# A hybrid encoder block: first query tile mixed into the key/value head, squares summed over features, and key halves copied by GpSimd's transfers

**Profile.** The page is one execution under the profiler, slowest core; times in us unless marked ns, Lnnn a source line. Parts: engine busy times, 40 slices in busy tenths (PEclk is TensorE's granted clock), DMA queues, the critical chain, the costliest instruction groups (busy, mean ns, idle before and its releaser), DMA issues.

```text
span 342.8 us, 4196 instructions; the slowest of 8 cores (340.5 to 342.8 us)
## 1 busy us (share of the span) xinstructions
PE 332.8 (97%) x1596; PEld 276.1 (81%) x1596; DVE 208.2 (61%) x341; ACT 162.4 (47%) x290; POOL 52.9 (15%) x49
## 2 busy tenths in 40 slices
PE   7899999999999999999999999999999999999992
PEld 4787888889898998988788888888888888888881
DVE  3589567766788989986645535353535353712444
ACT  3594497345778978876533131313232232412222
POOL 1072111000206347164600000000000000000010
PEclk9999999999999999999999999999999999999997
DMA  7982222223010221203384351323232332340023
GB/s 190 272 279 69 115 73 115 67 77 110 8 44 19 64 70 61 71 20 90 107 240 166 115 184 61 125 65 120 70 116 77 109 100 85 118 129 0 32 93 122
DMA packets 12213, 34.67 MB, mean 101 GB/s; under 512 B 2336, under 2 KB 2848, under 8 KB 12192
## 3 DMA queue, kind: packets, MB, share of 16 engines
q1 hardware_dynamic: 11904, 34.12, 31.2%
q10 hardware_dynamic: 288, 0.27, 0.2%
HBM read 32.29 MB, written 2.10 MB: 100 GB/s over the span
## 4 chain that ended last, share of the span: by engine, by line
PE 87%; DMA 3%; DVE 3%; issue 2%; ACT 2%; SPq 1%; POOLq 0%; POOL 0%; ACTq 0%
PE bank L1061 25%; PE bank L1063 25%; PE bank L1062 25%; DMA arena_f<-in_x_t 3%; PE bank L1170 3%; DVE h_lo L729 2%; PE bank L1155 2%; PE bank L1157 2%; PE bank L1183 2%; PE bank L1182 2%; ACT h_hi L492 1%; SPq L307 0%; ACT u L504 0%; SPq L311 0%; DVE w_lo L723 0%
## 5 line engine op out<-in xcount | busy, mean ns | idle before, releaser
L1061 PE MATMUL bank<-h_hi,w_hi 128*128 128x512 f32 (+1 forms) x288 | 107.8, 374 | 0.4 <-DVE w_lo L723 0.4
L1063 PE MATMUL bank<-h_hi,w_lo 128*128 128x512 f32 (+1 forms) x288 | 106.7, 370 | 0.0
L1062 PE MATMUL bank<-h_lo,w_hi 128*128 128x512 f32 (+1 forms) x288 | 106.7, 370 | 0.0
L723 DVE TENSOR_TENSOR w_lo<-raw,w_hi 128x1024 fp32r<-128x1024 f32 (+1 forms) x52 | 61.7, 1194 | 47.3 <-ACT w_hi L487 47.3
L1061 PEld LDWEIGHTS bank<-h_hi,w_hi 128*128 128x128 f32 x288 | 54.3, 188 | 10.0 <-DVE w_lo L723 0.8
L1063 PEld LDWEIGHTS bank<-h_hi,w_lo 128*128 128x128 f32 x288 | 54.3, 189 | 9.9
L1062 PEld LDWEIGHTS bank<-h_lo,w_hi 128*128 128x128 f32 x288 | 54.3, 189 | 9.3
L487 ACT ACTIVATE w_hi<-raw 128x1024 fp32r<-128x1024 f32 (+1 forms) x52 | 50.9, 989 | 14.7 <-PE bank L1063 14.6
L590 ACT ACTIVATE arena_f<-arena_f 128x512 f32<-128x512 f32 x16 | 10.1, 632 | 45.5 <-DVE arena_f L824 45.5
L824 DVE TENSOR_TENSOR arena_f<-bank,rstd_row 128x512 f32<-128x512 f32 x26 | 17.8, 686 | 17.6 <-PE bank L1063 17.6
L474 POOL TENSOR_TENSOR y_rstd<-y_ms,minus_half 128x1 f32<-128x1 f32 x4 | 2.2, 550 | 165.0 <-DVE y_ms L960 165.0
(11 more groups left out here) (144 smaller groups left out, 511.4 us busy)
## 6 DMA issues: line engine op xcount, KB each, us to landing
raw<-in_w_in SPq DMA_DIRECT2D x32, 512.0 KB, 3.7
raw<-in_w_ab SPq DMA_DIRECT2D x8, 512.0 KB, 3.8
raw<-in_w_out SPq DMA_DIRECT2D x8, 512.0 KB, 3.7
arena_f<-in_x_t SPq DMA_DIRECT2D x8, 384.0 KB, 11.0
arena_f<-in_x SPq DMA_DIRECT2D x4, 512.0 KB, 5.0
out<-arena_f SPq DMA_DIRECT2D x6, 256.0 KB, 2.2
raw<-in_w_in SPq DMA_DIRECT2D x4, 256.0 KB, 5.8
g_final<-in_final_g SPq DMA_DIRECT2D x1, 512.0 KB, 7.0
```

The costliest lines, as they stand in the source:

```text
L723: nc.vector.tensor_tensor(w_lo[:, w % SPLITS, 0:n], raw[:, w % RAWS, 0:n], w_hi[:, w % SPLITS, 0:n].bitcast(F32), ALU.subtract).then_inc(s ...
L1061: nc.tensor.matmul(dst, a[0], b[0], start=start, stop=False)
L1062: nc.tensor.matmul(dst, a[0], b[1], start=False, stop=False)
L1063: return nc.tensor.matmul(dst, a[1], b[0], start=False, stop=stop)
```

**Starting point.**

| what | value |
|---|---|
| time before, median of 3 runs | 345.78 us (344.8 to 345.79) |
| the profiled execution's own time | 344.56 us |
| its span on the slowest core | 342.8 us (cores: 340.5 to 342.8) |
| TensorE matmul busy | 332.8 us, 97% |
| VectorE, ScalarE, GpSimd busy | 208.2, 162.4, 52.9 us |
| TensorE's share of the chain that ended last | 87% |
| granted TensorE clock, mean of each core | 0.990 to 0.998 |

**Reference program.**

```python
def rms_norm(x, g):
    xf = x * lax.rsqrt(jnp.mean(x * x, axis=-1, keepdims=True) + EPS)
    return xf * g
...
        h = rms_norm(x, norm_g[l])                       # x: 4096 x 1024, float32
        proj = jnp.einsum('bsd,de->bse', h, w_in[l])     # 1024 -> 4352 columns
        q, k, v, z_a, u_b, z_b, g_a, g_b = jnp.split(proj, offsets, axis=-1)
        attn = windowed_gqa(q, k, v, attn_sink[l]) * jax.nn.silu(z_a)   # 8 query heads, 2 key heads, 64 wide
        y_a = jnp.einsum('bsc,cd->bsd', attn, w_branch_a[l])
        pool = multiscale_pool(u_b, pool_w[l], pool_scale[l]) * jax.nn.silu(z_b)
        y_b = jnp.einsum('bsc,cd->bsd', pool, w_branch_b[l])
        merged = jax.nn.sigmoid(g_a) * y_a + jax.nn.sigmoid(g_b) * y_b
        x = x + jnp.einsum('bsd,de->bse', merged, w_out[l])
    return rms_norm(x, final_norm_g)
```

**Patch.** The weights of three tiles instead of two are loaded and split in pieces: key and value in quarters, the first query tile in halves, in a new order among the input's chunks. The first query tile's matmuls are mixed in between those of keys and values. The reduction of the squares stands behind four chunks of the second query tile instead of one, and the turn of the scale behind the first chunk of the third. On ScalarE the distance penalties of the eight heads (`scale_distances`) come ahead of `sum_hi`. The fourth weight tile and those behind it are loaded once all ten pieces are split. ScalarE writes each key head's high part into its own 64 rows only, and the copy of high and low parts into the other 64 rows, ScalarE's work before, is four transfers issued by GpSimd. The small constants come packed in one transfer and the final gain later, and the opening matmuls on the identity are three of 512 columns instead of two of 512 and two of 128.

```diff
-EARLY = 2
-CONSTANTS_AT = INDEX[("q", 3)]
-HALF = D // 2
+EARLY = 3
+EARLY_PIECES = (("k", 0), ("v", 0), ("q", 0), ("k", 1), ("v", 1), ("k", 2), ("v", 2), ("q", 1), ("k", 3), ("v", 3))
+EARLY_TILE = {"k": 0, "v": 1, "q": 2}
+EARLY_CHUNKS = {"k": 2, "v": 2, "q": 4}
+CONSTANTS_AT = INDEX[("za", 0)]
+FINAL_GAIN_AT = INDEX[("u", 1)]
...
         def split_count(w):
 
-            return EARLY + w + 1
+            return len(EARLY_PIECES) + max(w - EARLY + 1, 0)
 
         def raw_count(w):
 
-            return 16 * (w // RAWS + 1 - (w % RAWS < EARLY))
-
-        def early(w, half):
-            cols = slice(half * HALF, (half + 1) * HALF)
+            return 16 * (w // RAWS)
...
+            def load_final_gain():
+                sp.dma_start(g_final[:, :], final_g.to_broadcast([P, D])).then_inc(final_in, 16)
+
+
+            load_early(("k", 0))
+            load_input(0)
+            load_early(("v", 0))
+            load_input(1)
+            load_early(("q", 0))
+            load_early(("k", 1))
+            load_early(("v", 1))
+            load_input(2)
+            load_input(3)
+            load_early(("k", 2))
+            load_early(("v", 2))
+            load_input(4)
+            load_early(("q", 1))
+            load_input(5)
+            load_early(("k", 3))
+            load_early(("v", 3))
+            load_input(6)
+            load_input(7)
             for w in range(RAWS, NW):
                 if w == CONSTANTS_AT:
                     load_constants()
+                if w == FINAL_GAIN_AT:
+                    load_final_gain()
...
+            def duplicate_keys():
+
+                pool.wait_ge(k_hi_done, 1)
+                pool.wait_ge(k_lo_done, 1)
+                for part in (k_hi, k_lo):
+                    for kv in range(2):
+                        rows, to = slice(kv * HD, (kv + 1) * HD), slice((1 - kv) * HD, (2 - kv) * HD)
+                        pool.dma_start(part[kv][to, :], part[kv][rows, :]).then_inc(keys_both, 16)
+
+            duplicate_keys()
...
+            def scale_distances():
+
+                act.wait_ge(made, 7)
+                for hd in range(NH):
+                    ins = nc.scalar.activation(bias[:, hd, :], dist, ACT.Copy, scale=-(2.0 ** -(hd + 1)))
+                ins.then_inc(bias_scaled, 1)
 
             act.dma_start(g_col[:, :], norm_g_t).then_inc(gain_in, 16)
             act.wait_ge(made, 1)
             nc.scalar.activation(ones_r[:, :], ones[:, :], ACT.Copy).then_inc(ones_done, 1)
+            act.wait_ge(made, 5)
+            nc.scalar.activation(dist, dist, ACT.Abs).then_inc(dist_abs, 1)
             act.wait_ge(gain_in, 16)
             input_hi(0)
 
             act.wait_ge(split_hi, 1)
-            split_early(1, 0)
+            split_early(("v", 0))
             input_hi(1)
-            split_early(0, 1)
+            split_early(("q", 0))
+            split_early(("k", 1))
+            split_early(("v", 1))
             input_hi(2)
-            split_early(1, 1)
-            for k in range(3, KD):
-                input_hi(k)
-                input_square(k - 3)
-            split(2)
-            for k in range(KD - 3, KD):
+            input_hi(3)
+            input_square(0)
+            split_early(("k", 2))
+            split_early(("v", 2))
+            input_hi(4)
+            input_square(1)
+            split_early(("q", 1))
+            input_hi(5)
+            input_square(2)
+            split_early(("k", 3))
+            split_early(("v", 3))
+            input_hi(6)
+            input_square(3)
+            input_hi(7)
+            split(INDEX[("k", 0)] + AHEAD)
+            for k in range(4, KD):
                 input_square(k)
-            act.wait_ge(made, 5)
-            nc.scalar.activation(dist, dist, ACT.Abs).then_inc(dist_abs, 1)
+            scale_distances()
...
                 for kv in range(2):
                     rows = slice(kv * HD, (kv + 1) * HD)
-                    for to in (slice(0, HD), slice(HD, P)):
-                        ins = nc.scalar.activation(k_hi[kv][to, :], k_t[rows, :], ACT.Copy)
+                    ins = nc.scalar.activation(k_hi[kv][rows, :], k_t[rows, :], ACT.Copy)
                 ins.then_inc(k_hi_done, 1)
...
-            split(INDEX[("k", 0)] + AHEAD)
             sum_hi()
             split(INDEX[("v", 0)] + AHEAD)
             keep_rstd()
@@ -667,9 +702,6 @@
                 split(INDEX[("q", j)] + AHEAD)
                 if j == 0:
                     key_hi()
-                if j == 1:
-                    scale_distances()
-                    key_lo_both()
                 query_hi(j)
...
-            split(2)
+            input_lo(3)
+            split_early(("k", 2))
+            split_early(("v", 2))
+            input_lo(4)
+            split_early(("q", 1))
+            input_lo(5)
+            split_early(("k", 3))
+            split_early(("v", 3))
+            input_lo(6)
+            input_lo(7)
+            split(INDEX[("k", 0)] + AHEAD)
...
+                def keys_and_values(k):
                     pe.wait_ge(h_hi_done, k + 1)
                     for t in tiles:
-                        if first:
-                            pe.wait_ge(split_hi, EARLY * half + INDEX[t] + 1)
+                        pe.wait_ge(split_hi, early_split(t[0], k))
                         own_and_halo(t, k, w_hi, h_hi, k == 0, False)
                     pe.wait_ge(h_lo_done, k + 1)
                     for t in tiles:
                         own_and_halo(t, k, w_hi, h_lo, False, False)
                     for t in tiles:
-                        if first:
-                            pe.wait_ge(split_lo, EARLY * half + INDEX[t] + 1)
+                        pe.wait_ge(split_lo, early_split(t[0], k))
                         ins = own_and_halo(t, k, w_lo, h_hi, False, k == KD - 1)
                         if k == KD - 1:
                             ins.then_inc(tile_done, 1)
+
+                def first_queries(k):
+                    pe.wait_ge(split_lo, early_split("q", k))
+                    dense(("q", 0), range(k, k + 1))
+
+                keys_and_values(0)
+                keys_and_values(1)
+                first_queries(0)
+                first_queries(1)
+                keys_and_values(2)
+                for k in range(3, KD):
+                    keys_and_values(k)
+                    first_queries(k - 1)
+                first_queries(KD - 1)
...
-                    pe.wait_ge(k_lo_both, 1)
+                    pe.wait_ge(keys_both, 16 * 4)
...
-            for n in (T, T, P, P):
+            for n in (T, T, T):
                 ins = nc.tensor.matmul(bank[4][:, 0:n], ident[:, :], scratch[:, 0, 0:n], start=True, stop=True)
             ins.then_inc(warmed, 1)
-            keys_and_values()
-            dense(("q", 0))
-            dense(("q", 1), range(0, 1))
+            head()
+            dense(("q", 1), range(0, 4))
             reduce_squares()
-            dense(("q", 1), range(1, 5))
+            dense(("q", 1), range(4, KD))
+            dense(("q", 2), range(0, 1))
             turn_rstd()
-            dense(("q", 1), range(5, KD))
-            dense(("q", 2))
+            dense(("q", 2), range(1, KD))
             dense(("q", 3))
...
```

More of the change, by code:

```diff
@@ L50 @@
 UNITS = 2 * NB
+NCONST = 2 + NH + NG + NG * 2 * EDGE
 HEAD_TILES = [("k", 0), ("v", 0)] + [("q", j) for j in range(4)] + [("za", j) for j in range(4)]
@@ L85, in cols_of, with build @@
     return P if kind == "mix" else D
-def build(nc, x, x_t, w_in_t, w_ab_t, w_out_t, pool_w, attn_sink, pool_scale, norm_g_t, final_g,
-          edge_mask, edge_counts, out):
+def build(nc, x, x_t, w_in_t, w_ab_t, w_out_t, pool_w, norm_g_t, final_g, consts, out):
     with ExitStack() as ctx:
@@ L119, in build @@
         minus_half = sb("minus_half", [P, NT])
-        edges = sb("edges", [P, 2])
-        recip = sb("recip", [P, NG, 2, EDGE])
-        sink = sb("sink", [P, NH])
+        const = sb("const", [P, NCONST])
+        edges = const[:, 0:2]
+        sink = const[:, 2:2 + NH]
+        half_scale = const[:, 2 + NH:2 + NH + NG]
+        recip = const[:, 2 + NH + NG:NCONST].rearrange("p (g s e) -> p g s e", g=NG, s=2)
         minus_sink = sb("minus_sink", [P, NH])
-        half_scale = sb("half_scale", [P, NG])
         row_max = sb("row_max", [P, 2, G])
@@ L185, in build @@
         gain_in = sem("gain_in")
+        final_in = sem("final_in")
         const_in = sem("const_in")
@@ L192, in build @@
         xt_in = [sem(f"xt_in{k}") for k in range(KD)]
-        early_in = [[sem(f"early_in{w}{half}") for half in range(2)] for w in range(EARLY)]
+        early_in = {piece: sem(f"early_in_{piece[0]}{piece[1]}") for piece in EARLY_PIECES}
         raw_in = [sem(f"raw_in{i}") for i in range(RAWS)]
@@ L216, in build @@
         k_lo_done = sem("k_lo_done")
-        k_lo_both = sem("k_lo_both")
+        keys_both = sem("keys_both")
         v_turned = sem("v_turned")
@@ L265, in build @@
         stored = sem("stored")
```

(88 more changed lines are left out.)

**Estimate beforehand.** TensorE was taken to set the time from about 27 to 330 us. Gaining 0.5 us at the reduction, losing about 0.5 us at the third query tile, sum about nothing: 345.6 us, range 343.0 to 347.8.

**Effect.** Change in run time: +2.1%.

| what | before | after |
|---|---|---|
| median time | 345.29 us (344.8 to 345.79) | 352.91 us |
| ratio to the kernel before, 95% interval | | 1.0208 (1.0172 to 1.0245) |
| span of the profiled execution, slowest core | 342.8 us | 351.2 us |
| spans of the cores | 340.5 to 342.8 us | 345.6 to 351.2 us |
| granted TensorE clock, mean of each core | 0.990 to 0.998 | 0.980 to 0.991 |

The time rose by 7.6 us by the medians and by 2.1% by the ratio, well outside the predicted range. Three executions took 351.65 to 352.97 us and give the ratio; a fourth, 389.8 us with one die at a clock of 0.81 to 0.86, counts in the median alone.

The account below looks back on a forecast made before the run.

Parts of the forecast that it names:

- this very chain: Head: ten pieces split, fourth tile's load, its split, squares and their sum come late; TensorE waits about 2.2 us.
- the key copies: Copies leave ScalarE by GpSimd's transfers well ahead of the scores, off the path: no gain.
- The chain's length: Head: pieces split at 22.3 us, load 3.7 us to 26.0, then ScalarE and VectorE work to 35.6 us.
- The distance penalties: Head, on ScalarE: scaling distances ahead of the sum's high part takes 3.4 us of the chain.
- a wait of about 2.2 us: Before the reduction of the squares: TensorE wants them near 33.4 us, gets them at 35.6 us.
- the fifth tile's split: Third query tile: waiting for its split loses about 0.5 us again.
- The mixed head's gain: Head: keys, values and first query end at about 30.6 us against 33.3 us, up to 2.7 us saved.
- The rival for a faster kernel: Head: ten pieces split some 2 us earlier, squares in time, full 2.7 us kept, 343.0 us; faster by over 0.3%: 0.38.

**Why the prediction was wrong.**

I forecast 345.6 us (343.0 to 347.8), about no change; the kernel took 352.9 us against 345.3 us.

**The main cause.** The change lets the load of the fourth weight tile (the second query tile) wait until all ten early pieces are split, and ScalarE, which works in order, splits that tile ahead of squaring input chunks 4 to 7. The tile landed at 30.8 us on the slowest core, ScalarE idled 7.7 us for it, the reduction of the squares started at 39.9 us, TensorE waited 3.6 us for it, and its granted clock stood at 0.50 from about 38.2 us, within that wait, to about 48.5 us. With that load alone ungated the kernel took 345.6 us; with the late load kept but the squares taken first, 346.7 us.

**Where the cost would come from: right.** The forecast named this very chain, from the ten pieces over the load, the split and the squares to TensorE's wait. It also said that the key copies lie off the path: with the copies back on ScalarE the kernel took 351.8 us, not clearly different. Their transfers are issued by 59 us and the last low part lands some 5 us later, against a first score matmul on those parts at 83.2 us.

**The chain's length: too short by 4.2 us.** I put the squares' sum at 35.6 us; it was ready at 39.8 us. Two terms were too small. The pieces were split at 25.4 us, not 22.3: the prediction priced VectorE's slow passes over input chunks, at 2.35 us each, and named no price for the pieces of weights, which are slowed as well while GpSimd adds squares. VectorE, after the change (start us, us, engine, line, operation):

```profile
17.27 1.02 DVE L761 SCALAR_TENSOR_TENSOR h_lo<-arena_f,g_col,h_hi 128x768 fp32r<-128x768 f32 x1 [0.38 <-ACT h_hi L524]
18.52 2.02 DVE L768 TENSOR_TENSOR w_lo<-raw,w_hi 128x512 fp32r<-128x512 f32 x1 [0.24 <-ACT w_hi L530]
20.47 2.61 DVE L761 SCALAR_TENSOR_TENSOR h_lo<-arena_f,g_col,h_hi 128x768 fp32r<-128x768 f32 x1
23.00 2.40 DVE L768 TENSOR_TENSOR w_lo<-raw,w_hi 128x256 fp32r<-128x256 f32 x2
```

The same h_lo pass takes 1.02 us alone and 2.61 us beside GpSimd's adds, which run from 18.1 to 24.8 us; a half tile's low part takes 2.02 us, against 0.69 us at 10.3 us. The Trainium skill, in "GPSIMD Engine Reference", section "Specifications", says that GpSimd shares its SBUF interfaces with VectorE and contends with instructions that read two SBUF inputs; the passes slowed here are of that kind, and the trace agrees. The load then took 5.3 us, not 3.7: three loads of 512 KB are released by the same event and share the DMA engines (0.86 MB had moved when the first of them, 0.5 MB, was in), where 3.7 us was the median of loads spread over the kernel.

**The distance penalties: right in size, but not what could be won back.** I put 3.4 us for them and the chain took 3.3 us there. With them moved behind the reduction the sum's high part started only 0.5 us earlier (37.5 instead of 38.0 us) and the kernel still took 350.9 us: ScalarE's penalties run beside VectorE's four sums, which end at 37.4 us and which I had left out.

**The clock: the step that was missing.** I forecast a wait of about 2.2 us and priced it at its own length; it was 3.6 us. Within it the clock halves and stays so behind it (windows of the slowest core after the change; the granted clock is the third number from the end):

```profile
38.00:40.00 2.00, 0.14 (x1) 0.14 (x1) 0.96 (x1) 1.76 (x3) 0.00 (x0) 0.55 0.00 0
40.00:42.00 2.00, 2.00 (x10) 2.00 (x11) 0.00 (x0) 0.00 (x0) 0.00 (x0) 0.50 0.00 0
```

From the reduction at 39.9 us to the turn of the scale at 48.8 us TensorE took 8.9 us; 1.3 us for the reduction and five chunks of 0.70 us would be 4.8 us. The reduction itself came 3.8 us later than the kernel before reached the same point of its work (36.1 us). The kernel thus lost 3.8 us by lateness and 4.1 us behind it, 7.9 us of the 8.4 us by which the span of the slowest core grew. With filler matmuls in the waits the clock held on seven of eight cores, the slowest among them, and the kernel took 350.7 us with the reduction just as late: net 2.2 us for the clock, since a wait of 1.4 us for the fifth tile's split came into the open. The slowest core's profile agrees: with the fillers it took 6.6 us from the reduction to the turn, instead of 8.9 us. The Trainium skill, in "TensorE: Matmul & The Clock Gate", section "What's actually happening", says that the throttled state is the default and activity releases it, at 1.2 GHz against 2.4 GHz; the granted clock of 0.50 behind the wait, with matmuls 0.43 us apart instead of 0.23 us, agrees.

**The mixed head's gain: half of what I put.** The first query tile's matmuls were mixed in among those of keys and values so that TensorE has work while input arrives. I expected the end of the first query tile at 30.6 us instead of 33.3 us, up to 2.7 us. It came at 32.1 us, 1.2 us earlier: from the first real matmul at 6.7 us it took 25.4 us, of which 22.4 us are matmuls at full pace, and the 3.0 us of losses are 1.6 us more than my sum left room for. Of them 1.2 us are waits for the high and low parts of input chunks (0.6 us each). TensorE then waited 0.9 us for the fourth tile's split as well, so that it wanted the squares at 36.2 us and not at 33.4 us; that is why a sum 4.2 us late made the wait only 1.4 us longer than the 2.2 us I forecast. Even that is not kept at once: with the fourth tile ungated, TensorE waits 1.4 us for the fifth tile's split (I had put about 0.5 us), and the kernel takes 345.6 us. With that split taken earlier as well it took 344.1 us, 0.9963 (0.9948 to 0.9977) of the kernel before, and that is what the mixed head is worth together with the opening matmuls, the packed constants and the key copies, none of which a run separates from it.

**The rival for a faster kernel** in the forecast (pieces split 2 us earlier, 343.0 us) had the right lever and too large an effect: the load ungated altogether gave 345.6 us. No rival for a much slower kernel was named, and one was on the table, as the forecast wait itself was long enough to ask what it does to the clock.

**What to carry to other kernels.**

When a buffer's reload waits for more work than before, follow that load to the engine that takes it, and look at what stands behind it in that engine's order: a late tile costs little by itself (1 us here) and much when a chain that everything needs queues behind its split. Give a forecast TensorE wait a second price, with the half clock behind it, even where the wait is short: here waits of 1.3 and 1.4 us right ahead of the reduction came with it, while waits of 1.4 us between full-width matmuls did not. Price a load by how many are released with it. When two engines alternate on a chain, write down both timelines before adding durations; what runs beside the other engine's work is not in the sum.

**What the runs showed of the hardware.**

The wait that lowered the clock did not have to be long. Ahead of the twelve 8-column matmuls of the reduction, with the key copies back on ScalarE, a single wait of 1.4 us on core 3 came with the half clock (it fell at about 35.8 us, within the reduction), and so did a wait of 0.6 us on core 2 of the kernel with filler matmuls; a core with a wait of 0.9 us in the kernel with the distance penalties moved later kept 1.00. With the fourth tile ungated all eight cores waited 1.4 us between two matmuls of 512 columns, and all kept 1.00. In the head of the kernel before, the clock fell to 0.50 between 8 and 10 us on the four cores with waits of 1.3, 1.4, 1.6 and 2.3 us and came back 3 to 4 us later, stayed at 1.00 on the three whose longest waits were 0.7 to 1.0 us, and reads 1.00 on core 0, which waited 1.6 us and whose matmuls all the same ran at half pace until 11 us. So the length of the wait alone does not tell what the clock does.

At the very start the clock column does not tell the pace. On the slowest core of the kernel before, real matmuls ran at half pace from 6.84 to 10.6 us, 0.61 us behind the opening matmuls; on the slowest core of the changed kernel, whose longer opening matmuls left no gap, the pace doubled at about 7.4 us. The granted clock reads 1.00 in both stretches, so here the matmuls' spacing tells. That the gap made the difference is not shown: in the changed kernel three cores with gaps of 0.9, 1.2 and 1.3 us ran at full pace from the first real matmul on. What the slowest core won this way went in part into waiting for input, 0.64 us at 13 us.
